# Two of the last tiles' eight loads of w_q made as 16 transfers of 8 partitions each

**Profile.** The page is one execution under the profiler, slowest core; times in us unless marked ns, Lnnn a source line. Parts: engine busy times, 40 slices in busy tenths (PEclk is TensorE's granted clock), DMA queues, the critical chain, the costliest instruction groups (busy, mean ns, idle before and its releaser), DMA issues.

```text
span 1646.5 us, 15950 instructions
## 1 busy us (share of the span) xinstructions
PE 1347.7 (82%) x5050; PEld 663.0 (40%) x5050; DVE 1057.5 (64%) x2852; ACT 351.9 (21%) x794; POOL 777.3 (47%) x848
## 2 busy tenths in 40 slices
PE   8899999898788987966859875677878877778887
PEld 7766584433355644632313320122333333323333
DVE  5624268866777989975655766444565666666656
ACT  3321332302242322011001120111222222222222
POOL 3000015766676657765557777345433333333331
PEclk9999999999999988988879998699989998998999
DMA  4222837999999999999999999999999999999995
GB/s 176 74 86 90 307 128 243 393 412 411 409 409 409 411 408 410 408 409 412 398 414 409 402 409 412 412 413 417 422 421 422 421 421 423 421 422 421 422 421 235
DMA packets 130211, 599.35 MB, mean 364 GB/s; under 512 B 15824, under 2 KB 15824, under 8 KB 97360
## 3 DMA queue, kind: packets, MB, share of 16 engines
q0 software_dynamic: 115776, 536.92, 80.8%
q1 hardware_dynamic: 14208, 61.15, 9.6%
q10 hardware_dynamic: 144, 0.26, 0.0%
HBM read 596.18 MB, written 2.10 MB: 363 GB/s over the span
## 4 chain that ended last, share of the span: by engine, by line
DMA 48%; PE 34%; DVE 8%; issue 4%; POOL 3%; ACT 2%; DVEq 1%; ACTq 0%; POOLq 0%; SPq 0%
DMA arena<-in_peer_v,arena 20%; DMA arena<-in_peer_uv,arena 19%; DMA arena<-in_peer_u,arena 9%; PE psum L1179 7%; PE psum L1092 5%; PE psum L1157 4%; PE psum L825 4%; DVE arena L2083 3%; PE psum L836 2%; POOL arena L761 2%; PE psum L1073 1%; DVE arena L1595 1%; POOL arena L749 1%; PE psum L1059 1%; ACT arena L1474 1%
## 5 line engine op out<-in xcount | busy, mean ns | idle before, releaser
L2083 DVE CUSTOM_DVE_ANT_0 arena<-arena,psum 128x1024 f32<-128x1024 f32 x512 | 623.5, 1218 | 416.4 <-DMA arena<-in_peer_uv,arena 244.9
L1179 PE MATMUL psum<-arena 128*128 128x512 f32 x884 | 428.9, 642 | 94.3 <-ACT arena L1474 93.0
L749 POOL DMA_INDIRECT arena<-in_peer_u,arena x288 | 273.8, 951 | 354.9 <-DVE arena L1955 204.6
L1157 PE MATMUL psum<-arena 128*32 128x512 f32 x1152 | 280.8, 725 | 134.2 <-DMA arena<-in_peer_v,arena 134.0
L781 POOL DMA_INDIRECT arena<-in_peer_uv,arena x220 | 206.9, 940 | 330.0 <-PE psum L1179 286.9
L761 POOL DMA_INDIRECT arena<-in_peer_v,arena x288 | 272.3, 946 | 144.7 <-issue 74.7
L1179 PEld LDWEIGHTS psum<-arena 128*128 128x128 f32 x884 | 176.7, 205 | 351.0 <-issue 219.6
L1157 PEld LDWEIGHTS psum<-arena 128*32 128x32 f32 x1152 | 47.2, 118 | 319.1 <-DMA arena<-in_peer_v,arena 230.9
L825 PE MATMUL psum<-arena 128*128 128x512 f32 x256 | 118.5, 610 | 2.0 <-DVE st L1637 1.9
L1092 PE MATMUL psum<-arena 128*128 128x512 f32 x224 | 98.7, 594 | 1.3 <-ACT arena L1397 1.3
L836 PE MATMUL psum<-arena 128*128 128x256 f32 x384 | 90.5, 394 | 7.8 <-ACT arena L1238 5.7
(11 more groups left out here) (323 smaller groups left out, 1378.4 us busy)
## 6 DMA issues: line engine op xcount, KB each, us to landing
arena<-in_w_in SPq DMA_DIRECT2D x28, 1024.0 KB, 7.8
arena<-in_w_out SPq DMA_DIRECT2D x16, 512.0 KB, 7.4
arena<-in_peer_w_q SPq DMA_DIRECT2D x16, 512.0 KB, 14.4
arena<-in_peer_w_q SPq DMA_DIRECT2D x8, 1024.0 KB, 13.0
arena<-in_peer_u,arena POOLq DMA_INDIRECT x292, 15.9
arena<-in_peer_v,arena POOLq DMA_INDIRECT x292, 16.5
arena<-in_peer_uv,arena POOLq DMA_INDIRECT x220, 29.7
arena<-in_x SPq DMA_DIRECT2D x4, 512.0 KB, 3.9
```

What stands on the lines that cost most here:

```text
L749: pool.indirect_dma_start(row, None, u_d, bass.IndirectOffsetOnAxis(ap=eid[i % 2][:, c:c + 1], axis=0)).then_inc(landed, 16)
L1157: mm = pe.matmul(bank[6 + half][group * UK:(group + 1) * UK], zrows[k % 2][:, z0:z0 + ZW], row[:, half * 512:(half + 1) * 512], start=Fals ...
L1179: mm = pe.matmul(bank[y_bank[i][half]], diag_w[q % 2][:, j], row[:, D + half * 512:D + (half + 1) * 512], start=False, stop=c == SEL - 1 o ...
L2083: dve.tensor_tensor_reduce(row, row, h2p[i], 1.0, 0.0, ALU.mult, ALU.add, dots[:, c:c + 1]).then_inc(s["u_free"], 1)
```

**Starting point.**

- median of 3 runs: 1653.71 us (1646.51 to 1653.91)
- the profiled execution's own time: 1648.26 us
- its span: 1646.5 us
- busy: TensorE, VectorE, GpSimd, ScalarE: 82%, 64%, 47%, 21% of the span
- moved by DMA: 599.35 MB, mean 364 GB/s
- share of the chain that ended last: DMA, TensorE, VectorE: 48%, 34%, 8%

**Task.**

```python
def peer_ffn(h, w_q, keys1, keys2, u_tab, v_tab):
    q = (hf @ w_q).astype(jnp.float32).reshape(tokens, PEER_HEADS, 2, PEER_HALF)
    s1 = jnp.einsum('thd,hnd->thn', q[:, :, 0], keys1.astype(jnp.float32))
    s2 = jnp.einsum('thd,hnd->thn', q[:, :, 1], keys2.astype(jnp.float32))
    v1, i1 = lax.top_k(s1, PEER_TOPK)
    v2, i2 = lax.top_k(s2, PEER_TOPK)
...
    def block(args):
        xb, idb, gb = args
        u_sel = u_tab[idb].astype(jnp.float32)
        act = jax.nn.gelu(jnp.einsum('tkd,td->tk', u_sel, xb.astype(jnp.float32)), approximate=False)
        return jnp.einsum('tk,tkd->td', gb * act, v_tab[idb].astype(jnp.float32))
```

**Change tried.** Slabs 5 and 7 are no longer loaded with one transfer of 128 partitions each, but with 16 transfers of 8 partitions (64 KB) each. The source, the destination, the queue, the place in the order and all bytes are the same. The count that TensorE waits for is raised, since each transfer adds 16: `WQ_SECOND` is 16 * (24 + 15 * 2) = 864 in the place of 384.

```diff
 SCALE_AT, BEGIN = 32, 40
+BY_EIGHTS = (5, 7)
+WQ_SECOND = 16 * (3 * DC + (P // 8 - 1) * len(BY_EIGHTS))
...
             sp.wait_ge(*filled("wo", 3, 1))
-            for c in (3, 4, 5, 7):
+            for c in (3, 4):
                 sp.dma_start(w_q_s[c], w_q_d[:, c]).then_inc(s["wq_in"], 16)
+            for c in BY_EIGHTS:
+                for p in range(0, P, 8):
+                    sp.dma_start(w_q_s[c][p:p + 8], w_q_d[p:p + 8, c]).then_inc(s["wq_in"], 16)
...
                     if i % 2 == 0:
-                        pe.wait_ge(s["wq_in"], 16 * DC * (3 if t >= GT else 1 + i // 2))
+                        pe.wait_ge(s["wq_in"], WQ_SECOND if t >= GT else 16 * DC * (1 + i // 2))
```

**Predicted.** The prediction took transfers, at 409 to 414 GB/s, to bound the kernel. It summed 1653.7 + 5.1 (uneven load) + 1 (short wait) = 1659.8 us, taken as 1659 since part of the 5.1 may be hidden; range 1646 to 1671.

**After the run.** Run time went up by 1.2%.

With the change the kernel takes 1669.31 us (median of 10 runs, 1664.06 to 1680.10), against 1649.37 us before (10 runs, 1646.51 to 1653.91) in the same comparison. The ratio is 1.012, interval 1.0096 to 1.0143: 20 us slower. The prediction was 1659 us, which was a rise of 5.3 us over the 1653.7 us known then; its range reached from 1646 to 1671.

A forecast was written before the change was run, and what follows sets the result against it.

The forecast's parts named there:

- That the change acts on the DMA engines' time, not on SyncE's: On SyncE's queue: 30 more issues at 436 ns keep it busy until about 837 us, not 823, off the path.
- the 14 us forecast: On SyncE: 14 us more of issuing, from 30 added issues at 436 ns each.
- The uneven load: In the two slabs' loads: the same 8 of 16 engines carry 131 KB more each, delaying each gather by 5.1 us.
- the cost per byte: On the 8 engines: 131 KB more each, priced at 410 / 16 = 25.6 GB/s per engine, is 5.1 us.
- The short wait of the query product for the last slab: On TensorE, at the product that needs the last slab: 1 us, since the later issuing about uses up the slack.
- 14 us of slack: Between the last slab's landing at about 841 us and the start of the product that needs it at 854.86.
- The rivals that would give about 1645 us: Two ways to a faster kernel, about 1645 us; chance of faster 0.17.
- an even pace that keeps TensorE and the gathers from stalling: Small pieces no longer crowd out gathers in one lump, for which TensorE waited 5.63 us; about 1645 us, faster 0.17.
- the engines beyond the eight were the later ones: On the DMA engines: those that the small transfers don't use were the later ones; about 1645 us, faster 0.17.

**Why the prediction was wrong.**

**The main cause.** The changed kernel is 20 us slower (1669.31 us for 1649.37) because each small transfer fills 8 neighbouring partitions with 8 KB each. Several DMA engines that write to a few neighbouring partitions at once get slower packets, and the expert gathers on the DMA engines slow down with them. Four measurements show it. On an otherwise idle core the two slabs took 7.3 us whole and 31 us in 32 transfers of 8 neighbouring partitions. In the kernel, 16 neighbouring partitions per transfer, which all 16 engines serve, still cost 12.5 us; the same number and size of transfers with the 16 partitions 8 apart (and the rows that are read) cost 6.3 us. Reading rows that lie 4 apart in device memory, with 8 neighbours still written together, kept the whole loss (1669.88 us). And 32 small transfers of 32 bytes a row beside whole slabs cost nothing (1649.47 us), so it is neither the issues nor their completion signals. What inside the chip the neighbours share, the runs don't show.

**How it reaches the end.** From 830 to 870 us the transfer rate was 221 to 235 GB/s for 409 to 416 before, with the DMA engines' busy share still at 1.0: packets took about twice as long. Gathers of `v` rows landed 41.6 us after their issue (median) for 16.7 us, GpSimd issued 12 of them in 65 us and not 23, waiting for buffers to come free, and the missing 8.7 MB at 410 GB/s are 21.3 us; the profiled spans differ by 21.9 us. The transfer rate is as high as before from there to the end (422 GB/s in most of the last slices, as before), so nothing gave that time back.

**That the change acts on the DMA engines' time, not on SyncE's: right.** The 32 issues took 10.87 us, less than the 14 us forecast (340 ns each from start to start, not 436), and as many issues beside whole slabs cost nothing that can be measured.

**The uneven load, forecast at 5.1 us: the mechanism is borne out, but it is the small part.** The prediction read from packet counts that a transfer of 8 rows uses at most 8 engines, and took them to be the same 8. The count of packets after, 224 more, fits 8 data packets and 8 signals each. On the idle core 8 to 11 packets were under way at a time (16 or more with transfers of 16 rows), although all 32 transfers were queued, which points to the same 8 engines for all of them.

In the layer the uneven load shows after the last packet of `w_q`. A kernel whose small transfers each fill 8 partitions 4 apart had that packet at 855.9 us. The rate was still short afterwards, and this time the busy share was low too (last three numbers: granted clock, DMA share, GB/s):

```profile
860.00:870.00 10.00, 8.94 (x19) 2.41 (x18) 5.11 (x11) 0.00 (x0) 4.29 (x6) 0.60 0.78 290
870.00:880.00 10.00, 10.00 (x39) 4.08 (x38) 5.01 (x9) 3.97 (x5) 6.24 (x8) 1.00 1.00 386
```

The same window with 16 neighbouring partitions on 16 engines, whose last packet of `w_q` ended at 852.3 us:

```profile
860.00:870.00 10.00, 8.71 (x19) 2.19 (x19) 5.13 (x11) 0.00 (x0) 4.85 (x6) 0.61 1.03 410
```

In the first of these kernels exactly 8 packets were under way in 29% of the time from 860 to 870 us, and never fewer; in the second never fewer than 16. That is what 8 engines with work left and 8 without look like. The shortfall, (410 - 290 + 410 - 386) x 10 us / 410, is 3.5 us. In the changed kernel, where 8 is the lowest count too, 67 GB/s are missing from 870 to 890 us, 3.3 us. No run changed the balance alone, so the size is read from these windows and not measured by itself.

**The step that failed** is the cost per byte. The prediction priced the 131 KB that each of 8 engines carries more "at 410 / 16 = 25.6 GB/s per engine", and let each gather come only those 5.1 us later. It took an engine's rate as fixed, whatever the engine writes to. From 830 to 850 us an 8 KB packet of `w_q` took 314 ns before, near 26 GB/s, and 595 ns in the changed kernel, and a 4 KB packet of a gather 312 ns for 159 (medians). Of the 21.3 us that the missing bytes stand for, 3.3 lie in the tail of the uneven load; the other 18 us, while the busy share was 1.0, are slower packets, for which the sum had nothing. The start was off as well: the kernel before is 4.3 us faster than the 1653.7 us that the sum began with, so the forecast of 1659 us missed the time by 10 us and the rise by 15. The Trainium skill ("SBUF — State Buffer", "Can I just issue two DMAs to hit both halves?") says that the ports are chosen by a single transfer's span of partitions and that only a transfer over all 128 reaches all 16. Read before predicting, that rule would have raised the question of the destination; this case's traces agree in order (31 us for 8 neighbours, 18 us for 16, 7.3 us for whole slabs).

**The short wait of the query product for the last slab, 1 us: wrong in kind.** The prediction let the slab land with its 14 us of slack about used up. The product began 24.4 us later, at 879.30 us, without waiting for `w_q`, whose last packet ended at 868.2 us. The gathered rows that TensorE's program sums ahead of it were late. The slack was counted for the wrong transfer.

**The rivals that would give about 1645 us: false.** One was an even pace that keeps TensorE and the gathers from stalling. TensorE's waits for `v` rows grew from 5.63 us to 9.28 us at the longest in that stretch: small pieces to neighbouring partitions don't leave the gathers alone, they hold them up more, and for longer. The other was that the engines beyond the eight were the later ones. The records don't name a packet's engine; if it was so, it was far from enough.

**What stays open.** Why the transfers to 8 partitions 4 apart still cost 13.3 us (1660.95 us against 1647.61). Its profiled execution, of 1657.11 us, has a span 8.9 us longer than the kernel before, and the missing bytes of its windows account for that (9.4 us), 3.5 us of them in the tail above. The rest of those bytes is missing from 830 to 860 us. From 830 to 850 us half of its packets kept nearly their time (median 166 ns for the 4 KB of a gather, 313 ns for 8 KB), but one gather packet in ten took 282 ns or more, and the runs don't show which. On the idle core too its packets were slower than those of whole slabs (386 ns for 309). And why gathers slow down so generally in the changed kernel, when only 8 engines carry the small transfers: from 860 to 865 us nine tenths of the gather packets took 274 ns or more.

**What to carry to other kernels.**

Leave a load of many partitions whole, or at least don't cut it into groups of neighbouring partitions: look at which partitions one transfer fills together, not only at its bytes and its number of packets. (Cutting by columns keeps all partitions in each piece; it wasn't tried here.) Where the rate falls while the DMA busy share stays at 1, packets of the same size have become slower, and the next thing to vary is what they write to and read from; where both fall, DMA engines lack work. The number of packets under way at one time tells how many engines take part. And price a load in a transfer-bound stretch by what it does to the gathers beside it: the missing bytes of a few windows, divided by the usual rate, gave the difference of the profiled spans to within 2 us in the changed kernel and in the four variants that still had a dip; one without a dip had a span 4.7 us longer all the same, so a loss that small can't be read from one execution.

**What the runs showed of the hardware that was not expected.**

- Two slabs of 1 MB took 7.3 us whole, 31 us in pieces of 8 neighbouring partitions, 18 us in pieces of 16, on an idle core. The packet of 8 KB went from 309 ns to 929 and 1032 ns. With pieces of 8 partitions 8 to 11 packets were under way at a time, with pieces of 16 never fewer than 16.
- Transfers of 8 neighbouring partitions slow others: with 2.1 MB sent in eights, gather packets of 4 KB took 312 ns for 159, and the whole rate fell from 416 to 221 GB/s (830 to 850 us).
- SyncE issued a transfer of 8 neighbouring partitions every 0.34 us (10.87 us for 32), one of 8 partitions 4 apart every 0.67 us (21.50 us), on the idle core as in the kernel.
- 32 more transfers with 32 bytes a row, and their signals, changed nothing in a stretch that is bound by transfers: 0.9996 (0.9979 to 1.0013).
